# The down projection of a streaming-encoder layer: from 44 full steps to seven half-size products

### What is the reference?

```python
D_MODEL, SEQ, D_FF = 1024, 1024, 2816
h = rmsnorm(x, ln_pre_ffn)
u = causal_dwconv(h @ w_ffn_up, conv_w, conv_b)
u_val, u_gate = jnp.split(u, 2, axis=-1)
f = jax.nn.gelu(u_gate, approximate=True) * u_val     # (1024, 2816)
x = x + rmsnorm(f @ w_ffn_down, ln_post_ffn)          # (1024, 2816) @ (2816, 1024)
```

### Which lines change?

The down projection becomes seven products of half size (Strassen's scheme in Winograd's form). With f cut into four blocks A11, A12 (rows 0 to 511), A21, A22 and the weights into B11, B12, B21, B22, each product multiplies 512 x 1408 by 1408 x 512, in 11 steps of 4 x 3 = 12 matmuls. VectorE makes the sums of blocks in SBUF, piece by piece (`x_sum`, `w_sum`), and joins the results in `evict`. In each of the 77 steps ScalarE makes two high parts of 128x512, GpSimd the low part of the weights, VectorE that of the activations. The weight blocks are loaded once and stay in SBUF. The last four steps go tile by tile, and the norms come at the end.

```diff
+        DOWN_ORDER = (1, 5, 6, 3, 7, 2, 4)
+        DOWN_STEPS = 7 * KH
+        X_BANKS, Z_BANKS = (6, 7, 1, 2), (3, 0, 4, 5)
+        POOL_STEPS = 2 * RING
...
+        def w_sums_at(s):
+            at = [(5, k) for k in range(KH) if k // 2 == s - POOL_STEPS]
+            at += [(i, s - start) for i, start in ((7, KH + 2), (6, 2 * KH - 1), (4, 5 * KH + 1))
+                   if start <= s < start + KH]
+            return at
...
+        def down_pe(pe):
+            def rows_of(s, tok):
+                i, k = down_product(s)
+                cols = slice(tok * P, (tok + 1) * P)
+                return product3(down_bank(i, tok), x_part(w_hi, s)[:, cols], x_part(w_lo, s)[:, cols],
+                                w_part(w_hi, s), w_part(w_lo, s), k == 0, k == KH - 1)
...
+            for s in range(DOWN_STEPS - RING):
+                i, k = down_product(s)
+                operands(s)
+                for tok in range(4):
+                    if k == 0:
+                        bank_free(i, tok)
+                    last = rows_of(s, tok)
+                last.then_inc(sem["mm_half"], 2)
+            for tok in range(4):
+                for s in range(DOWN_STEPS - RING, DOWN_STEPS):
+                    if tok == 0:
+                        operands(s)
+                    last = rows_of(s, tok)
+                last.then_inc(sem["mm_half"], 2)
...
+        def x_low(dve, s):
+            dve.wait_ge(sem["d_hi"], s + 1)
+            nc.vector.tensor_tensor(x_part(w_lo, s), x_operand(s), x_part(w_hi, s).bitcast(F32), ALU.subtract
+                                    ).then_inc(sem["d_lo"], 1)
+        def w_low_pool(pool, s):
+            pool.wait_ge(sem["hi_split"], SL_DOWN + s + 1)
+            nc.gpsimd.tensor_tensor(w_part(w_lo, s), w_operand(s), w_part(w_hi, s).bitcast(F32), ALU.subtract
+                                    ).then_inc(sem["slab_ready"], 1)
+        def x_sum(dve, s):
+            i, k = down_product(s)
+            if i not in (5, 6, 3, 7):
+                return
+            x_landed(dve, s)
+            if i == 5:
+                o, a, b, op = s_block(k), x_raw(s), x_raw(s, 1), ALU.add
...
+            nc.vector.tensor_tensor(o, a, b, op).then_inc(sem["s_sum"], 1)
+        def w_sum(dve, i, k):
+            if i == 5:
+                dve.wait_ge(sem["slab_ready"], SL_DOWN + down_at(1, k) + 1)
+                o, a, b = b11(k), b12(k), b11(k)
+            elif i == 6:
+                dve.wait_ge(sem["slab_ready"], SL_DOWN + down_at(5, k) + 1)
+                w_landed(dve, "b22", k)
+                o, a, b = b11(k), d_b22[:, k, :], b11(k)
...
+            nc.vector.tensor_tensor(o, a, b, ALU.subtract).then_inc(sem["u_sum"], 1)
...
+            for s in range(POOL_STEPS, DOWN_STEPS):            # ScalarE
+                w_high(act, s)
+                x_high(act, s)
+                copies(s)
+                if down_at(2) + 7 <= s < down_at(2) + 11:
+                    half_mean(s - down_at(2) - 7)
...
+            for s in range(POOL_STEPS, DOWN_STEPS):            # VectorE
+                if s == KH - 1:
+                    begin_phase(dve, 4)
+                if s + 1 < DOWN_STEPS:
+                    x_sum(dve, s + 1)
+                x_low(dve, s)
+                for i, k in w_sums_at(s):
+                    w_sum(dve, i, k)
+                evict(s)
+                tok = s - down_at(2) - 7
+                if 0 <= tok < 4:
+                    dve.wait_ge(sem["d_sq"], NT + tok + 1)
+                    weighted(tok, d_out[:, 4 + tok, second], d_out[:, 4 + tok, second], second)
+            for t in range(4):
+                dve.wait_ge(sem["d_sq"], NT + 4 + t + 1)
+                weighted(4 + t, d_out[:, t, :], d_out[:, t, :], every)
+            dve.wait_ge(sem["d_x_in"], 16 * MG + 32)
+            for t in range(4):
+                rstd(t)
+                dve.wait_ge(sem["d_scaled"], NT + 4 + t + 1)
+                residual(t, d_x0, every)
+            for tok in range(4):
+                t = 4 + tok
+                dve.wait_ge(sem["mm_half"], 2 * (SL_DOWN + DOWN_STEPS - RING) + 2 * tok + 2)
+                dve.wait_ge(sem["d_evac"], evicted(7, tok, 1))
+                c21 = d_out[:, t, first]
+                nc.vector.tensor_tensor(c21, down_bank(4, tok), c21, ALU.add).then_inc(sem["d_evac"], 1)
+                dve.wait_ge(sem["d_evac"], evicted(4, tok))
+                dve.wait_ge(sem["d_sq"], NT + 8 + tok + 1)
+                weighted(8 + tok, c21, c21, first)
+                rstd(t)
+                if tok < 3:
+                    dve.wait_ge(sem["d_scaled"], NT + 8 + tok + 1)
+                    residual(t, d_x1, every)
...
@@ up_act: the high parts of the first eight steps, among the last pairs' convolution and gate
+                w_high(act, q)
+                x_high(act, q)
             lin_g(FT - 2)
             lin_v(FT - 2)
-            down_hi(RING)
-            split_hi(act, RING, 1, 0, False)
+            w_high(act, RING)
+            x_high(act, RING)
             gelu(FT - 2)
...
@@ up_dve: their low parts, likewise
             taps(FT - 2, 1)
-            split_lo(dve, RING, 0, False)
+            x_low(dve, RING)
             taps(FT - 2, 0)
             f(FT - 2)
-            split_lo(dve, RING + 1, 1, False)
+            x_low(dve, RING + 1)
```

More of the change, by code:

```diff
@@ L2787, in mix_pe, with down_at, down_product @@
                         mix_transposes(pe, g - 1)
-        def piece(sp, k, hf, slot):
-            sp.dma_start(d_raw[:, slot, :], f_d[k, :, hf * HALF:hf * HALF + HALF]).then_inc(d_in[slot], 16)
+        KH = FT // 2
+        DOWN_ORDER = (1, 5, 6, 3, 7, 2, 4)
+        DOWN_STEPS = 7 * KH
+        X_BANKS, Z_BANKS = (6, 7, 1, 2), (3, 0, 4, 5)
+        POOL_STEPS = 2 * RING
+        def down_at(i, k=0):
+            return DOWN_ORDER.index(i) * KH + k
+        def down_product(s):
+            return DOWN_ORDER[s // KH], s % KH
@@ new lines, in down_slot, with b1_slab, b11, b12 @@
+        def down_slot(s):
+            return (SL_DOWN + s) % RING
+        def b1_slab(k):
+            if k < 2:
+                return d_b1_first[:, k, :]
+            return d_b1_mid[:, k - 2, :] if k < 10 else d_b1_last[:, :]
+        def b11(k):
+            return b1_slab(k)[:, 0:HALF]
+        def b12(k):
+            return b1_slab(k)[:, HALF:]
+        def s_block(k):
+            return d_s_lo[:, k, :] if k < 8 else d_s_hi[:, k - 8, :]
+        def x_raw(s, part=0):
+            return w_raw[:, down_slot(s), part * HALF:(part + 1) * HALF]
@@ new lines, in x_operand, with w_operand, x_part, w_part @@
+        def x_operand(s):
+            i, k = down_product(s)
+            return s_block(k) if i in (5, 6) else x_raw(s)
+        def w_operand(s):
+            i, k = down_product(s)
+            return {1: b11, 5: b11, 6: b11, 7: b12, 3: lambda k: d_b22[:, k, :],
+                    2: lambda k: d_b21[:, k, :], 4: lambda k: d_b21[:, k, :]}[i](k)
+        def x_part(parts, s):
+            return parts[:, down_slot(s), HALF:]
+        def w_part(parts, s):
+            return parts[:, down_slot(s), 0:HALF]
@@ new lines, in s_sums, with t_sums_done @@
+        def s_sums(i, k):
+            return 16 + (5, 6, 3, 7).index(i) * KH + k + 1
+        def w_sums_at(s):
[3 more added lines that the diff above has]
+            return at
+        W_SUMS = [what for s in range(DOWN_STEPS) for what in w_sums_at(s)]
+        def t_sums_done(i, k):
+            return AFTER_ROWS["u_sum"] + sum_count(FT - 1, 4) + W_SUMS.index((i, k)) + 1
@@ new lines, in evicted, with x_landed, w_load_at, w_landed @@
+        def evicted(i, tok, second=0):
+            return {6: 2 * tok + second, 3: 8 + tok, 7: 12 + 2 * tok + second, 2: 20 + tok, 4: 24 + tok}[i] + 1
+        def x_landed(eng, s):
+            n = SL_DOWN + s
+            eng.wait_ge(raw_in[n % RING], 16 * (n // RING) + 16 * (1 + FT // 2 + BLOCK_LOADS))
+        def w_load_at(block, k):
+            return ("b1", "b22", "b21").index(block) * KH + k
+        def w_landed(eng, block, k):
+            m = w_load_at(block, k)
+            eng.wait_ge(d_in[m % RING], 16 * (m // RING) + 16 * (14 + NT) + 16)
@@ new lines, in step_done, with x_load @@
+        def step_done(eng, s):
+            eng.wait_ge(sem["mm_half"], 2 * (SL_DOWN + s) + 2)
+        def x_load(sp, s):
+            i, k = down_product(s)
+            if s >= RING:
+                sp.wait_ge(sem["d_lo"], s - RING + 1)
+            j = down_slot(s)
+            if i in (1, 6):
+                sp.wait_ge(*f_stored(k))
+                sp.dma_start(w_raw[:, j, 0:HALF], f_d[k, :, 0:HALF]).then_inc(raw_in[j], 16)
+            elif i == 5:
+                sp.wait_ge(*f_stored(KH + k))
+                sp.dma_start(w_raw[:, j, :].rearrange("p (h n) -> p h n", h=2),
+                             f_d.rearrange("(h k) p n -> p h k n", h=2)[:, :, k, HALF:SEQ]).then_inc(raw_in[j], 16)
+            elif i == 7:
```

(235 more changed lines are left out.)

102 lines of the change are left out of this document (38 added, 64 removed).

### What did one profiled run look like?

How to read it: one execution, slowest core, us unless ns; L and a number is a source line. 1 busy time by engine, 2 the same in 40 slices (tenths; PEclk the granted TensorE clock), 3 DMA queues, 4 the chain that set the end, 5 groups by cost and what they waited for, 6 DMA issues and landing times. The chain is left out here.

```text
span 2262.0 us, 27952 instructions
## 1 busy us (share of the span) xinstructions
PE 2218.9 (98%) x10486; PEld 1837.5 (81%) x10486; DVE 1242.6 (55%) x1395; ACT 688.3 (30%) x1069; POOL 1529.4 (68%) x982
## 2 busy tenths in 40 slices
PE   8999999999999999999998999999899999999998
PEld 7888888889878888877775888878778888888887
DVE  7322222222626666678887434224877777775554
ACT  4323333221222222212223111025444444443322
POOL 5787777766456555489773478861999999965442
PEclk9999999999999999999999999999999999999999
DMA  4333333322372433366566656643122222245444
GB/s 180 101 114 108 108 111 112 111 87 111 119 243 89 131 122 122 98 198 190 171 182 195 196 204 232 220 149 131 56 75 84 84 84 84 93 168 209 139 141 152
DMA packets 178031, 311.18 MB, mean 138 GB/s; under 512 B 12721, under 2 KB 92849, under 8 KB 177905
## 3 DMA queue, kind: packets, MB, share of 16 engines
q1 hardware_dynamic: 177472, 308.37, 41.5%
q10 hardware_dynamic: 432, 1.11, 0.1%
HBM read 219.25 MB, written 90.18 MB: 137 GB/s over the span
## 5 line engine op out<-in xcount | busy, mean ns | idle before, releaser
L428 PE MATMUL psum<-act_hi,w_hi 128*128 128x512 f32 x1272 | 505.8, 398 | 4.2 <-POOL w_lo L3164 1.2
L430 PE MATMUL psum<-act_hi,w_lo 128*128 128x512 f32 x1272 | 497.3, 391 | 0.0
L429 PE MATMUL psum<-act_lo,w_hi 128*128 128x512 f32 x1272 | 496.3, 390 | 0.0
L428 PEld LDWEIGHTS psum<-act_hi,w_hi 128*128 128x128 f32 x1272 | 240.0, 189 | 54.8 <-issue 2.9
L430 PEld LDWEIGHTS psum<-act_hi,w_lo 128*128 128x128 f32 x1272 | 239.3, 188 | 51.1
L429 PEld LDWEIGHTS psum<-act_lo,w_hi 128*128 128x128 f32 x1272 | 239.9, 189 | 46.9
L462 POOL TENSOR_TENSOR w_hi<-w_raw,zero_col 128x1024 fp32r<-128x1024 f32 x53 | 108.5, 2046 | 172.0 <-PE psum L430 154.4
L3206 POOL TENSOR_TENSOR w_lo<-w_raw,w_hi 128x1024 fp32r<-128x1024 f32 x44 | 110.4, 2513 | 126.4 <-ACT w_hi L3217 126.4
L2904 DVE TENSOR_TENSOR d_lob<-d_raw,d_hib 128x512 fp32r<-128x512 f32 x44 | 101.8, 2318 | 87.0 <-ACT d_hib L2898 87.0
L1069 POOL TENSOR_TENSOR w_lo<-w_raw,w_hi 128x512 fp32r<-128x512 f32 x80 | 105.0, 1313 | 65.0 <-ACT w_hi L1027 65.0
L465 POOL TENSOR_TENSOR w_lo<-w_raw,w_hi 128x1024 fp32r<-128x1024 f32 x53 | 144.4, 2724 | 4.1
(11 more groups left out here) (320 smaller groups left out, 5053.2 us busy)
## 6 DMA issues: line engine op xcount, KB each, us to landing
w_raw<-in_w_stream SPq DMA_DIRECT2D x225, 512.0 KB, 4.2
proj_scratch<-stage SPq DMA_DIRECT2D x40, 512.0 KB, 5.1
r_x<-proj_scratch SPq DMA_DIRECT2D x64, 256.0 KB, 3.7
value_scratch<-stage SPq DMA_DIRECT2D x24, 512.0 KB, 3.7
proj_scratch<-side_out SPq DMA_DIRECT2D x48, 256.0 KB, 2.4
d_raw<-ffn_scratch SPq DMA_DIRECT2D x44, 256.0 KB, 3.6
ffn_scratch<-u_lin_v SPq DMA_DIRECT2D x20, 512.0 KB, 5.4
r_v<-value_scratch SPq DMA_DIRECT2D x32, 256.0 KB, 4.2
```

The source lines that it names most:

```text
L428: nc.tensor.matmul(o, s_hi, m_hi, start=start, stop=False)
L429: nc.tensor.matmul(o, s_hi, m_lo, start=False, stop=False)
L430: return nc.tensor.matmul(o, s_lo, m_hi, start=False, stop=stop)
```

### How long did it take before?

| what | value |
|---|---|
| median of 3 runs | 2264.42 us (2263.29 to 2264.46) |
| the profiled execution's own time | 2264.26 us |
| its span | 2262.0 us |
| granted TensorE clock, mean | 0.997 |
| TensorE busy | 2218.9 us, 98% of the span |
| VectorE busy | 1242.6 us, 55% |
| ScalarE busy | 688.3 us, 30% |
| GpSimd busy | 1529.4 us, 68% |

### Faster or slower?

The kernel now needs 0.57% more time.

| | before | after |
|---|---|---|
| median | 2264.44 us (4 runs, 2263.29 to 2265.23) | 2278.12 us (4 runs, 2275.98 to 2279.33) |
| ratio to before, 95% interval | | 1.0057 (1.0045 to 1.0069) |
| the profiled execution's own time, its span | 2264.26 us, 2262.0 us | 2275.98 us, 2273.6 us |

What follows compares the result with a forecast made beforehand. The prediction took the stage to be bound by TensorE, almost without waits. Its terms, -30 + 10 + 5 + 12 = -3 us, with some overlap left out of the charges, gave 2259 us as likeliest, range 2245 to 2274.

Steps and rivals of the forecast that it cites:

- Saving of 30 us on TensorE: Matmul phase on TensorE: seven products need 924 of 1056 matmuls; removing 132 saves 30 us, all on the path.
- 10 us for VectorE and GpSimd taking turns in the second and third product: Steps 9 to 32: SBUF turns make steps 3.1 us, about 3.3 in the third product, against 2.74; gives back about 10 us.
- 5 us for the start: First steps: they end twice as often while VectorE still owes the last pairs' convolution; charged 5 us.
- one delay, the eighth step's: Start: VectorE was done with the last pairs' convolution at about 2046 us; the eighth step would want it at 2035.
- 12 us for the end: Tail after the last splits: VectorE ends some 20 us behind TensorE instead of 7; charged 12 us.
- The allowance of 2 us for overlap: Whole sum: some overlap that the charges leave out, taken off the sum of -3 us to reach 2259 us.
- the way to slower: First five products: evictions fill remaining gaps, every step about 3.1 us, another 12 us, ending at 2271; chance of slower 0.23.

### Why was the prediction wrong?

The forecast was 2259 us, a little faster, with 2245 to 2274 as its range; it took 2278.1 us, slower by 0.57%. The main cause of the measured outcome: the 132 matmuls did go, and TensorE waited as long as they had taken, since VectorE and GpSimd, in turns on SBUF, and the loads could not feed a step of half the length. TensorE's waits and slow matmuls rose from 2.0 to 32.0 us, which cancels the 29.9 us saved, and the end behind TensorE grew from 6.9 to 19.2 us.

Two steps of the forecast failed. It put the residual loads at nothing, and they cost 9.7 us; it put the start at 5 us, which cost 10.2 us. With the 2 us that it took off for overlap, these make nearly all of the difference between the forecast and the 11.6 us between the two profiled spans; the other terms together came out within 0.3 us.

- **Saving of 30 us on TensorE: right.** 132 x 0.2267 us = 29.9 us, and no more than that was on the path.
- **10 us for VectorE and GpSimd taking turns in the second and third product: right in size and mechanism.** The step of the third product was forecast at 3.3 us and took 3.20 us, and the two products cost 9.0 us. With the weights' low parts of these two products moved to VectorE, and nothing else changed, VectorE's step fell to 2.59 us and the kernel took 12.2 us less, 1.0003 of before; by the profiles 7.4 us of that lie in the two products. So leaving the weights' low parts to GpSimd in all steps is what these two products could not bear.
- **5 us for the start: mis-sized, 10.2 us.** The charge was read from one delay, the eighth step's, and left out that pauses come several times (2.5, 1.1 and 2.1 us). Behind the first and the third, matmuls start 0.43 us apart for a while: the granted clock was 0.83 as a mean from 2030 to 2050 us. The pauses are the larger part: in the profile with the residual loads late the clock did not fall there, and the start still cost 8.4 us. With the splits ahead of the last pairs' work, the start cost 7.4 us, the second and third product 2.3 us more, and the kernel took as long, 1.0058 of before; in the kernel after, VectorE was busy 10.0 of every 10 us from 2040 to 2080 us. No run removes the loss at the start, so that its cause is shown by the waits of the trace alone.
- **Left out: the residual loads, 9.7 us.** The forecast counted engines and not the queue. At step 50 SyncE issues a 2 MB load, waits for it, issues another, and only then fetches the activations of the fifth product. VectorE waited 12.07 us, TensorE stood 6.75 us, and the clock cost the rest. With these loads behind the last activation load and without the wait between them, and nothing else changed, the kernel took 9.5 us less, 1.0015 of before. This wait stands in the source of the change, in SyncE's program, which the excerpt of the diff does not show.
- **12 us for the end: right in size and mechanism, the size in part by luck.** It grew by 12.3 us, because VectorE comes to the last four row tiles only when rows 0 to 511 are done, 2.5 us after the last matmul. The parts of the forecast (four weightings and four residuals of 1.25 us, four chains of 3.7 us) add up to 24.8 us, and it put the end at 20 us without saying what would overlap TensorE. Measured were 28.6 us from the first weighting on, of which 9.4 us ran before TensorE's last matmul ended. With the weights of rows 0 to 511 taken earlier, and nothing else changed, the end shrank from 19.2 to 11.3 us, but TensorE's waits grew by 6.6 us and the kernel gained only about 2.5 us, which is not clear of noise.
- **The allowance of 2 us for overlap and the way to slower (evictions, the joining of results on VectorE, 2271 us): not what happened.** The stretches with evictions, outside the pause for the loads, cost about what they cost before (3.0 us against 1.8 us).

The sum with what was measured: -29.9 + 30.0 + 12.3 = 12.4, less 0.8 us of an earlier start, is the 11.6 us between the two spans. The losses were of separate origin: the residual edit and the low-part edit together gave 22.6 us (0.9957 of before), about the 21.7 us of the two alone. With both, the change is faster than before by 0.43%.

What a pause cost beyond itself is told by the rows: the granted clock was 0.62 as the mean of the 10 us from 2170 us, with TensorE standing still for 6.75 us of them, and the matmuls behind started 0.43 us apart, at the lower of the two levels. The Trainium skill, "TensorE: Matmul & The Clock Gate", section "Wait — 56ns, not 53.3ns?" of Part 1, gives 426.7 ns between two starts of 512 columns at 1.2 GHz; the trace agrees with its 0.43 us.

### What carries over to other kernels?

Before fewer matmuls are paid with more elementwise work, work out the time of one new step on VectorE plus GpSimd together, since SBUF operands put them in turns. Here three VectorE instructions of 0.6 us and one of 1.29 us on GpSimd did not fit into the 2.72 us that TensorE needs for a step, and four of 0.6 us on VectorE did. In that place the faster engine doing both beat two engines. And read the loads in the order in which their engine issues them: here a 2 MB load with a wait behind it, and a second one, held up the next activation load, and VectorE stood idle for 12.07 us.

### What did the runs show of the hardware?

- A GpSimd subtraction of 1.29 us lasted 13.11 us in the profile with rows 0 to 511 weighted early and 6.49 us in the one with the residual loads late, while VectorE ran two-input sums on SBUF nearly without a gap. TensorE lost 6.06 us to the first. The turns of the two engines were not even there; in the kernel after, with VectorE as busy, the same subtraction took 1.7 us.
- A pause of TensorE of 6.9 us cost 9.7 us in all. One of 2.5 us at 2030 us also had slow matmuls behind it, but one of the same length in the profile with the residual loads late had none. The losses of about 0.5 us a step in the third product had none either: the granted clock from 2100 to 2110 us was 1.00.
- Moving work to a busier engine made it faster: VectorE with four instructions of 0.6 us had a shorter step (2.59 us) than with three and GpSimd beside it (3.20 us).
